# Channel sums of a LayerNorm ahead of one product, and pooling work shared out anew between VectorE and GpSimd

### Which function is being tuned?

```python
def layernorm(x, g, b):                      # over the 512 channels of the convolution
    mu = jnp.mean(x, axis=-1, keepdims=True)
    var = jnp.mean(jnp.square(x - mu), axis=-1, keepdims=True)
    return (x - mu) * lax.rsqrt(var + EPS) * g + b

def causal_multiscale_pool(u, w_pool, pool_scale):   # 4 groups of 128 channels, windows 2, 4, 8, 16
    ...
        outs.append((c - lag) / cnt - ug[:, :, g])   # trailing mean minus the token
    y = einsum('bsgc,gcd->bsgd', stack(outs), w_pool)
    return y * pool_scale

def conformer_conv(v, ...):
    u = a * sigmoid(b); u = depthwise_conv_31(u) + b_dw
    return silu(layernorm(u, ln_g, ln_b)) @ w_pw

for i in range(2):
    ...
    x = x + (gate_pool * y_pool + gate_conv * y_conv) @ w_mix_out[i]
    x = x + memory_cross_attention(...)      # its k and v products come from mem alone
    x = x + (swiglu if i == 0 else top-2-of-8 expert swiglu)
```

### Which lines change?

The four chunks are summed on VectorE by a strided reduction, so that the mean and the variance take one product each; both stand inside the products of v 0 and v 1. The constants of the variance go into ScalarE's square root, which reads PSUM. The pooled rows behind the first 16 positions are scaled and subtracted in one operation on VectorE. The low half of the pooled rows and the gated additions move to GpSimd. Some splits change their place.

```diff
@@ set-up
+        eps = sb("eps", [P, 1])
+        views = ((pu, 0), (s1, 0), (s2, 1), (s1, 0), (s2, 1))
+        chunk_sum = [fin_gain[:, 2 * i:2 * i + 2, :].rearrange("p a b -> p (a b)") for i in range(2)]
@@ GpSimd
-                    g.tensor_scalar(w[:, c - w0, 2 * PPAD:], w[:, c - w0, 2 * PPAD:], 1.0 / WINDOWS[c], None,
-                                    ALU.mult).then_inc(pool_step, 1)
...
-                    g.tensor_tensor(w[:, c - w0, 2 * PPAD:], w[:, c - w0, 2 * PPAD:], pu[:, c, 2 * PPAD:],
-                                    ALU.subtract).then_inc(pool_step, 1)
+                pool.wait_ge(pool_step, o + POOL_STEPS)
+                for i, (w, w0) in enumerate(((s1, 0), (s2, 1))):
+                    pool.wait_ge(pooled_hi, 2 * L + i + 1)
+                    g.tensor_tensor(XL[:, i:4:2, :], w[:, i - w0:CC - w0:2, PPAD:PPAD + S],
+                                    XH[:, i:4:2, :].bitcast(F32), ALU.subtract).then_inc(pooled_lo, 1)
...
+                for b in range(4):
+                    pool.wait_ge(zp_ready, 8 * L + 2 * b + 2)
+                    pool.wait_ge(zc_ready, 4 * L + b + 1)
+                    gc = gates[:, 8 + 2 * b:10 + 2 * b, :]
+                    g.tensor_tensor(gc, gc, gates[:, 2 * b:2 * b + 2, :], ALU.add).then_inc(z_ready, 1)
@@ ScalarE
-                if n < NA - 1 and (kind, j) not in (("cout", 1), ("v", 2)):
+                if n < NA - 1 and (kind, j) not in (("cout", 1), ("v", 2), ("v", 1)):
                     hi(n + 2)
...
                 if kind == "v" and j == 1:
-                    hi(n + 3)
-                    act.wait_ge(cvar, L + 1)
-                    a.activation(sqc[:, 0, :], sqc[:, 1, :], ACT.Sqrt).then_inc(cstd, 1)
+                    act.wait_ge(*full(("var", L)))
+                    a.activation(sqc[:, 0, :], bk(("var", L))[:, 0:S], ACT.Sqrt, bias=eps[:, 0:1],
+                                 scale=1.0 / CW).then_inc(cstd, 1)
+                    hi(n + 2)
...
+                    act.wait_ge(pool_tail, CC * (L + 1))
                     a.activation(XH[:, 0:4:2, :], s1[:, 0:4:2, PPAD:PPAD + S], ACT.Copy).then_inc(pooled_hi, 1)
                     a.activation(XH[:, 1:4:2, :], s2[:, 0:3:2, PPAD:PPAD + S], ACT.Copy).then_inc(pooled_hi, 1)
+                    hi(n + 3)
...
                 if kind == "cout":
+                    if j == 0:
+                        hi(n + 3)
                     for b in (2 * j, 2 * j + 1):
-                        if b == 1:
-                            hi(n + 3)
@@ VectorE
-                if n < NA - 1 and (kind, j) not in (("cout", 1), ("q", 0), ("v", 2)):
+                if n < NA - 1 and (kind, j) not in (("cout", 0), ("cout", 1), ("q", 0), ("v", 0), ("v", 1), ("v", 2)):
                     lo(n + 2)
...
+                if (kind, j) == ("k", 3):
+                    dve.wait_ge(conv_step, (L + 1) * TAPS * CC)
+                    v.tensor_reduce(chunk_sum[0], acc.rearrange("p c s -> p s c"), X_AXIS, ALU.add).then_inc(csum, 1)
                 if (kind, j) == ("v", 0):
...
+                    dve.wait_ge(csq_ready, L + 1)
+                    v.tensor_reduce(chunk_sum[1], sqc.rearrange("p c s -> p s c"), X_AXIS, ALU.add).then_inc(csum, 1)
+                    lo(n + 2)
                 if (kind, j) == ("v", 1):
-                    dve.wait_ge(*full(("var", L)))
-                    v.tensor_scalar(sqc[:, 1, :], bank[5][:, 0:S], 1.0 / CW, EPS, ALU.mult, ALU.add).then_inc(cvar, 1)
+                    dve.wait_ge(pool_step, L * POOL_STEPS + 2 + CC)
+                    for c in range(CC):
+                        w, w0 = views[c + 1]
+                        tail = w[:, c - w0, 2 * PPAD:]
+                        v.scalar_tensor_tensor(tail, tail, 1.0 / WINDOWS[c], pu[:, c, 2 * PPAD:], ALU.mult,
+                                               ALU.subtract).then_inc(pool_tail, 1)
                     dve.wait_ge(cstd, L + 1)
                     v.reciprocal(sqc[:, 2, :], sqc[:, 0, :]).then_inc(crstd, 1)
+                    lo(n + 2)
...
-                    v.tensor_tensor(XL[:, 0:4:2, :], s1[:, 0:4:2, PPAD:PPAD + S], ...
-                    v.tensor_tensor(XL[:, 1:4:2, :], s2[:, 0:3:2, PPAD:PPAD + S], ...
                     lo(n + 3)
...
                 if kind == "cout":
...
-                        v.tensor_tensor(gc, gc, gates[:, 2 * b:2 * b + 2, :], ALU.add).then_inc(z_ready, 1)
+                    lo(n + 2)
                     for b in (2 * j, 2 * j + 1):
...
-                    if j == 0:
-                        lo(n + 3)
@@ TensorE
+                        if between and between[0] == (t, k):
+                            column_sums(between[1], L)
...
+            def column_sums(name, L):
+                i = name == "var"
+                pe.wait_ge(csum, 2 * L + 1 + i)
+                ps = claim((name, L))
+                done(te.matmul(ps[:, 0:S], ones[:, :], chunk_sum[i], start=True, stop=True), (name, L))
...
-                    token_major(n, kind, L, j, mTh, mTl)
-                    if j == 0:
-                        ... (4 products by ones of acc, ("mean", L))
-                    if j == 1:
-                        ... (4 products by ones of sqc, ("var", L))
+                    token_major(n, kind, L, j, mTh, mTl,
+                                between={0: ((1, 1), "mean"), 1: ((0, 3), "var")}.get(j))
```

More of the change, by code:

```diff
@@ L383, in trunk @@
             "pads_zero", "vec_ready"))
-        c_half = sem("const_minus_half")
+        c_half, c_eps = sem("const_minus_half"), sem("const_eps")
         sq_done, var_ready, rstd_ready, xn_ready, ht_hi, ht_lo = (sem(n) for n in (
@@ L390, in trunk @@
             "pool_step", "pooled_hi", "pooled_lo", "zpool_ready", "conv_step"))
-        cen_ready, csq_ready, cvar, cstd, crstd, cnorm, csilu, s_hi, s_lo = (sem(n) for n in (
-            "conv_centred", "conv_squared", "conv_var", "conv_std", "conv_rstd", "conv_normed", "conv_silu",
-            "s_hi", "s_lo"))
+        cen_ready, csq_ready, csum, cstd, crstd, cnorm, csilu, s_hi, s_lo = (sem(n) for n in (
+            "conv_centred", "conv_squared", "conv_chunks_summed", "conv_std", "conv_rstd", "conv_normed",
+            "conv_silu", "s_hi", "s_lo"))
+        pool_tail = sem("pool_tail")
         zc_ready, z_ready, z_hi, z_lo, x_add, kT_ready, v_ready, qT_ready = (sem(n) for n in (
@@ L417, in trunk @@
         DISPATCH_STEPS = 20
-        POOL_STEPS = 2 + 5 * CC
+        POOL_STEPS = 2 + 3 * CC
         def full(label):
@@ L528, in read @@
                 "mean": lambda: (cen_ready, L + 1),
-                "var": lambda: (cvar, L + 1),
+                "var": lambda: (cstd, L + 1),
                 "cout": lambda b: (zc_ready, 4 * L + b + 1),
@@ L739, in _ @@
             g.memset(mhalf[:, :], -0.5).then_inc(c_half, 1)
+            g.memset(eps[:, :], EPS).then_inc(c_eps, 1)
             g.memset(tri[:, :, :], 1.0).then_inc(tri_ready, 1)
@@ L759, in _ @@
                 g.memset(s2[:, :, 0:PPAD], 0.0).then_inc(pool_step, 1)
-                views = ((pu, 0), (s1, 0), (s2, 1), (s1, 0), (s2, 1))
                 for i in range(CC):
@@ L774, in _ @@
                                     ALU.mult).then_inc(pool_step, 1)
-                    g.tensor_scalar(w[:, c - w0, 2 * PPAD:], w[:, c - w0, 2 * PPAD:], 1.0 / WINDOWS[c], None,
-                                    ALU.mult).then_inc(pool_step, 1)
-                pool.wait_ge(pool_step, o + 2 + 3 * CC)
+                pool.wait_ge(pool_step, o + 2 + 2 * CC)
                 for c in range(CC):
@@ L989, in _ @@
                 if kind == "v" and j == 1:
-                    hi(n + 3)
-                    act.wait_ge(cvar, L + 1)
-                    a.activation(sqc[:, 0, :], sqc[:, 1, :], ACT.Sqrt).then_inc(cstd, 1)
+                    act.wait_ge(c_eps, 1)
+                    act.wait_ge(*full(("var", L)))
+                    a.activation(sqc[:, 0, :], bk(("var", L))[:, 0:S], ACT.Sqrt, bias=eps[:, 0:1],
+                                 scale=1.0 / CW).then_inc(cstd, 1)
+                    hi(n + 2)
                     a.activation(unused[:, 2 * L + 1:2 * L + 2], ones[:, 0:1], ACT.Silu)
@@ L1351, in _ @@
                         v.tensor_tensor(acc[:, c, :], acc[:, c, :], sqc[:, 2, :], ALU.mult).then_inc(cnorm, 1)
[L1352 to L1357, removed]
                     lo(n + 3)
@@ L1369, in _ @@
                                         ALU.mult).then_inc(zc_ready, 1)
-                        dve.wait_ge(zc_ready, 4 * L + b + 1)
-                        v.tensor_tensor(gc, gc, gates[:, 2 * b:2 * b + 2, :], ALU.add).then_inc(z_ready, 1)
+                    lo(n + 2)
                     for b in (2 * j, 2 * j + 1):
@@ L1799, in q_part, with token_major @@
                     done(ins, ("q", L, j))
-            def token_major(n, kind, L, j, left_h, left_l, ready=None):
+            def token_major(n, kind, L, j, left_h, left_l, ready=None, between=None):
                 wh, wl = split(n)
```

### What did one profiled run look like?

How to read it: one execution, slowest core, us unless ns; L and a number is a source line. 1 busy time by engine, 2 the same in 40 slices (tenths; PEclk the granted TensorE clock), 3 DMA queues, 4 the chain that set the end, 5 groups by cost and what they waited for, 6 DMA issues and landing times.

```text
span 1438.3 us, 20274 instructions
## 1 busy us (share of the span) xinstructions
PE 1420.4 (99%) x7599; PEld 1227.3 (85%) x7599; DVE 1142.0 (79%) x1045; ACT 906.7 (63%) x817; POOL 74.6 (5%) x110
## 2 busy tenths in 40 slices
PE   9999999999999999999999999999999999999997
PEld 8998898888889998898888888888888888888885
DVE  7997755554457997655898988888889888898997
ACT  6446455543435445554777777777787777777775
POOL 1005000000000004001400000000000000000200
PEclk9999999999999999999999999999999999999999
DMA  9565854565655555537999999999999999999990
GB/s 310 175 196 190 321 205 143 189 195 177 198 181 175 178 170 166 174 134 307 381 397 372 397 384 377 390 360 403 394 363 392 374 384 392 364 395 385 379 390 32
DMA packets 189227, 413.19 MB, mean 287 GB/s; under 512 B 8846, under 2 KB 94190, under 8 KB 189166
## 3 DMA queue, kind: packets, MB, share of 16 engines
q1 hardware_dynamic: 184366, 398.41, 76.8%
q0 software_dynamic: 3328, 12.58, 2.3%
q10 hardware_dynamic: 1472, 1.34, 0.3%
HBM read 397.10 MB, written 15.20 MB: 287 GB/s over the span
## 4 chain that ended last, share of the span: by engine, by line
PE 85%; issue 6%; DVE 4%; ACT 2%; POOL 2%; DMA 1%; ACTq 0%; POOLq 0%; DVEq 0%; SPq 0%
PE bank L1677 26%; PE bank L1679 26%; PE bank L1678 26%; DVE WL L1204 1%; PE bank L2079 1%; PE bank L1992 1%; PE bank L1973 1%; DVE arena L1260 1%; ACT WH L875 1%; DMA xrows<-ysb 0%; POOL xn L765 0%; DVE arena L1332 0%; PE bank L2086 0%; PE bank L2049 0%; PE bank L1721 0%
## 5 line engine op out<-in xcount | busy, mean ns | idle before, releaser
L1567 DVE TENSOR_TENSOR WL<-arena,WH 128x2048 fp32r<-128x2048 f32 x261 | 594.5, 2291 | 78.7 <-ACT WH L1129 78.6
L1129 ACT ACTIVATE WH<-arena 128x2048 fp32r<-128x2048 f32 x261 | 500.7, 1919 | 125.3 <-PE bank L1679 125.3
L1677 PE MATMUL bank<-WH,XH 128*128 128x512 f32 x1008 | 397.2, 394 | 3.3 <-DVE XL L1375 2.6
L1679 PE MATMUL bank<-WH,XL 128*128 128x512 f32 x1008 | 392.9, 390 | 0.0
L1678 PE MATMUL bank<-WL,XH 128*128 128x512 f32 x1008 | 392.3, 389 | 0.0
L1204 DVE TENSOR_TENSOR WL<-arena,WH 128x2048 fp32r<-128x2048 f32 (+1 forms) x109 | 248.7, 2283 | 104.7 <-ACT WH L875 104.7
L875 ACT ACTIVATE WH<-arena 128x2048 fp32r<-128x2048 f32 (+1 forms) x109 | 206.1, 1894 | 59.2 <-PE bank L1679 56.8
L1677 PEld LDWEIGHTS bank<-WH,XH 128*128 128x128 f32 x1008 | 189.2, 188 | 43.5 <-issue 4.9
L1679 PEld LDWEIGHTS bank<-WH,XL 128*128 128x128 f32 x1008 | 189.2, 188 | 40.0
L1678 PEld LDWEIGHTS bank<-WL,XH 128*128 128x128 f32 x1008 | 189.4, 188 | 38.1
L1677 PE MATMUL bank<-XH,WH 128*128 128x256 f32 x592 | 168.5, 285 | 2.0 <-DVE XL L1356 1.6
(11 more groups left out here) (275 smaller groups left out, 1354.3 us busy)
## 6 DMA issues: line engine op xcount, KB each, us to landing
arena<-in_w_moe_gu SPq DMA_DIRECT2D x128, 1024.0 KB, 6.3
arena<-in_w_moe_down SPq DMA_DIRECT2D x88, 1024.0 KB, 7.2
arena<-in_w_moe_gu SPq DMA_DIRECT2D x96, 512.0 KB, 6.3
arena<-in_w_in SPq DMA_DIRECT2D x27, 1024.0 KB, 5.0
arena<-in_w_ffn_gu SPq DMA_DIRECT2D x44, 512.0 KB, 4.8
arena<-in_w_xkv SPq DMA_DIRECT2D x16, 1024.0 KB, 5.2
arena<-in_w_ffn_down SPq DMA_DIRECT2D x11, 1024.0 KB, 4.9
arena<-in_w_mix_out SPq DMA_DIRECT2D x8, 1024.0 KB, 5.1
```

The costliest lines, as they stand in the source:

```text
L1129: a.activation(WH[:, (NA + i) % HL, :], raw[s], ACT.Copy).then_inc(hi_ready, 1)
L1567: v.tensor_tensor(WL[:, (NA + i) % HL, :], raw[(i % NM) % RING_M], WH[:, (NA + i) % HL, :].bitcast(F32), ALU.subtract).then_inc(lo_ready, 1)
L1677: te.matmul(out, ah, bh, start=start, stop=False, skip_group_check=shared)
L1679: return te.matmul(out, al, bh, start=False, stop=stop, skip_group_check=shared)
```

### How long did it take before?

| | |
|---|---|
| time, median of 3 (lowest to highest) | 1441.04 us (1440.77 to 1441.59) |
| the profiled execution: its time, its span | 1440.02 us, 1438.3 us |
| TensorE busy | 1420.4 us, 99% of the span |
| VectorE busy | 1142.0 us, 79% |
| ScalarE busy | 906.7 us, 63% |
| GpSimd busy | 74.6 us, 5% |
| granted TensorE clock | 0.996 |

### Faster or slower?

Change in run time: -0.22%.

| | before | after |
|---|---|---|
| time, median of 10 runs each | 1440.83 us | 1437.23 us |
| lowest to highest | 1439.94 to 1441.59 us | 1436.93 to 1438.38 us |
| span of the profiled execution | 1438.3 us | 1436.6 us |
| granted TensorE clock | 0.996 | 0.995 |

The changed kernel takes 0.9978 of the time before, with a 95% interval of 0.997 to 0.9986: 3.6 us less, where 4.9 us were forecast. The profiled execution of the change is the slowest of its ten (1438.38 us), so the two spans differ by 1.7 us only.

What follows compares the result with a forecast made beforehand. The prediction took TensorE to bound the stage: products -5.7 us, old waits -4.2 us, all waits after the change +5 us, sum -4.9 us. It forecast 1436.1 us, range 1432.5 to 1439.5 us.

Steps and rivals of the forecast that it cites:

- TensorE hardly waits in this stage: Mixer stage: TensorE waits only 1.6 us for the pooled low half and 2.6 us for that of the gated sums.
- 5.7 us for the products: Mean and variance products on TensorE: one chunk instead of four leaves a quarter of 7.6 us, so 5.7 us go.
- About 1.2 us for a chunk sum: New sums of the four chunks on VectorE: each put at about 1.2 us; a pass over 128x1024 took 1.23 us.
- The waits for the sums: TensorE at mean and variance: first sum ready about in time, waits of some tenths of a microsecond likely.
- The split for the third value unit: VectorE weight split, now behind the second chunk sum: may come up to 1 us late.
- the gated sums come no later than before: Gated additions moved to GpSimd: each slower, but VectorE no longer splits the next weights ahead of the gating products.
- The pooled low half was counted as free on GpSimd: Low half of pooled rows moved to GpSimd, whose 128x1024 pass took 1.89 us; no slowing of VectorE beside it charged.
- its counter-case: Strided sums twice as long, every stage split at 3.77 us: each layer waits about 4 us more, 1444 us; slower had 0.09.
- The estimate of all waits: All TensorE waits of the stage after the change: 5 us over both layers, against 4.2 us before.
- old waits gone: TensorE's waits for the low halves of pooled rows and gated sums: at most 4.2 us could go.

### Why was the prediction right, and where its steps missed?

**The main cause.** The gain of 3.6 us is the difference of two effects that the runs could part. The single mean and variance products, the pooled tails fused on VectorE and the new places of the splits shorten the mixer stages of both layers, from the first product of v 0 to the end of mix, by 7.5 us (108.04 to 100.54 us, in a run with the two moves to GpSimd undone, which took 1433.17 us). The two moves to GpSimd give 4.6 us of it back (105.11 us with them; these lengths are from one trace of each kernel). How the 7.5 us divide among the first three was not parted; the single products alone, put into the kernel before, bring nothing.

**The direction and the range were right.** The prediction said 1436.1 us, 1432.5 to 1439.5; measured were 1437.23 us. It gave 0.77 to a gain of over 0.2%; the gain is 0.22%, with an interval of 0.14 to 0.30%, so that edge is not decided. Its ground was that TensorE hardly waits in this stage, so that what leaves its queue counts. That holds only with a second condition: with the sums and single products alone put into the kernel before, it took 1441.67 us, no gain, since TensorE waited 6.7 us for the pooled rows, which GpSimd ended at 136.9 us in layer 0. In the changed kernel VectorE makes their tails, and no weight split runs beside GpSimd's further window sums, which take 3.42 us instead of 5.35 us; GpSimd ends its part at 130.1 us, so wpool can follow.

**5.7 us for the products was too much.** It was a share of their busy time, in which the ends of neighbours overlap. By the starts of the products that follow, each of the four sums (mean and variance, two layers) saves 1.2 us, 4.8 us in all.

**About 1.2 us for a chunk sum was too little.** It was taken from a pass over as many elements; the strided reductions took 2.0 us. The waits for the sums that were expected to be tenths of a microsecond were that: 0.3 to 0.5 us each, 1.2 us over both layers. The split for the third value unit, feared to be 1 us late, ended at 130.0 us, and v 2 follows v 1 without a gap.

**That the gated sums come no later than before is the step that failed.** The gated additions were thought slower on GpSimd, but paid for by the split that no longer stands in front of the gating products. Instead mix 0 started 25.6 us behind cout over both layers, against 24.0 us before, and mix 1 made up only 1.0 us of that. Both moves have a part in this: mix 0 started 24.7 us behind cout with the additions alone back on VectorE, 24.6 us with the pooled low half alone back, and 23.7 us with both back. The first addition of each pair took 1.29 us, the second up to 3.35 us beside a split on VectorE, and that split 3.1 us instead of 2.3 us. With the additions alone back, 0.69 us each, the kernel took 1435.61 us. The reason behind the step was sound: in that run mix 1 started 36.9 us behind cout over both layers, against 38.5 us before and 39.0 us with the change. What failed was that the additions on GpSimd cost more than the split gives back.

**The pooled low half was counted as free on GpSimd, and was not.** Beside it the four normalising products on VectorE took 3.63 us instead of 1.42 us, and TensorE waited 0.9 us for the low half of the normalised convolution ahead of cout, a wait that the prediction does not have. With the pooled low half alone back on VectorE the wait was gone and the kernel took 1435.44 us. It is the overlap that costs: with four products for each mean and variance and the low half still on GpSimd, GpSimd began it only as the normalising products ended, they took 1.42 us, and there was no wait ahead of cout either. The rows of before had the warning, a split of 3.77 us beside GpSimd; the prediction quoted it, used it only for its counter-case, and did not charge it to the work that it saw moving.

In the Trainium skill, "SBUF — State Buffer", section "SBUF: two separate sides", VectorE and GpSimd share a pair of ports by an exclusive lock: a VectorE operation with two SBUF inputs and a GpSimd operation that reads SBUF do not share it, the later one waits for the whole of the other. The trace agrees: the slow split begins 0.4 us behind the start of a gated addition of 1.29 us on GpSimd and takes 0.8 us longer than alone, and the addition behind it takes 3.34 us, about its own length and that of most of a split.

**The estimate of all waits was near for the wrong reason.** It was 5 us; the changed kernel's profile lists 5.6 us: 3.5 us ahead of mix, 0.9 us ahead of cout, and 0.7 and 0.5 us for the chunk sums. The prediction's reasons were the sums and a late split, and the larger part stood ahead of cout and mix. With the measured sizes its sum, products gone, old waits gone, new waits, reads -4.8 - 4.2 + 5.6 = -3.4 us.

**Left open.** With both moves undone the kernel was not run with four products, so what the single products are worth there was not measured; with the moves in, they are worth 0.6 us by the stages (105.74 us with four products) and 1.2 us by the times (1438.48 us). How the rest divides between the fused tails, the earlier place of the products and the order of the splits was not parted either.

### What carries over to other kernels?

Before work is taken from the bottleneck engine, look for the second chain that ends at nearly the same time: here the saving was worth nothing until the pooled rows came earlier too. Work moved from a busy engine to an idle one is not free if the two slow each other; charge both the slowed neighbour and the slower operation, by a row in which they already overlap. Read what an instruction costs TensorE from the start of the one behind it, not from its busy time.

### What did the runs show of the hardware?

- A 128x256 addition of two SBUF operands on VectorE took 0.42 us where no GpSimd pass stood in its way and 2.00 us where it fell on one; the strided reduction, which reads one tensor, took 2.05 us beside the same pass and 1.98 to 2.07 us wherever else it stood. GpSimd was at work beside it in each place, so its length with GpSimd idle was not measured; but it shows no wait of the length of a pass, and the pass beside it took 1.90 us, against 1.89 us with VectorE idle (in the run with four products).
- The strided reduction of 128x1024 elements took 2.0 us, where a scalar_tensor_tensor over as many took 1.23 us. The Trainium skill, "VectorE: DVE Perf Modes", section "The perf-mode tier table", puts tensor_reduce at the 1x rate, at which it gives 2.29 us for a tensor_tensor of 2048 elements; by that rate 1024 elements would take about 1.2 us, an estimate. The measurement differs, and decides. Reductions of the same kernel that read neighbouring elements, over 128x512 from PSUM, took 0.69 us; twice that, 1.4 us, is an estimate for 1024 elements. So the strided form may account for most of the difference; the two forms were not compared over the same data.
- TensorE idle for 3.1 and 3.6 us ahead of wpool (in the run with the sums alone) was followed by a granted clock of 0.62 of full speed over the 4.5 us behind it, so that part of it ran at the lower of the two levels, 1.2 GHz (the row is of layer 0). Wpool took 1.5 us longer in each layer. The waits of at most 1.0 us in the changed kernel left the granted clock of their stretches at 1.00.
